# Hybrid decoder trunk on eight cores: x tiles of blocks 0 to 2 transposed by VectorE and DMAs instead of TensorE

### What does this kernel compute?

```python
xbc = jax.nn.silu(causal_depthwise_conv(xbc, conv_w[i], conv_b[i]))
x_ssm, b_ssm, c_ssm = jnp.split(xbc, [...], axis=-1)
...
xdt = x * dtc[..., None]
decay_to_end = jnp.exp(a_cs[:, :, -1:] - a_cs).astype(dtype)
states = jnp.einsum("bclgn,bclgep->bcgepn", bc, xdt * decay_to_end[..., None])
...
def step(h, inp):
    s_c, d_c = inp
    return h * d_c[..., None, None] + s_c, h
```

### What does the change do?

In blocks 0 to 2 the x tiles are no longer transposed by TensorE. VectorE transposes each tile within its 32x32 blocks (`turn`, into xt); when a group's four tiles are there, 16 DMAs of 64 KB on the SyncE queue carry the blocks to their partitions (`turn_out`, into xp); VectorE multiplies by the weights in place (`xdd_scale`), ScalarE makes the high part, and GpSimd, not VectorE, the low part. B tiles, and all of block 3, keep TensorE's transposes. The channels of a group come out in another order, which the addition to the state puts right. The state's matmuls move from 4 to 6 slots behind the group's last projection (5 for the last group of block 2).

```diff
-            due[i + 2, "tr"] = [("cb", g) if t == "C" else ("tr", b, g, t)]
-            if b < LAST:
-                due[i + 2, "parts"] = [("bt_parts", b, g) if t == "B" else ("xdd_parts", b, g, t)]
+            if b == LAST or t == "B":
+                due[i + 2, "tr"] = [("cb", g) if t == "C" else ("tr", b, g, t)]
+            if b < LAST and t == "B":
+                due.setdefault((i + 2, "parts"), []).append(("bt_parts", b, g))
+            elif b < LAST:
+                due[i + 1, "turn"] = [("turn", b, g, t)]
                 if t == GT - 1:
-                    due[i + 4, "group state"] = [("state_mm", b, g, t), ("state", b, g)]
+                    due[i + 7, "turn_out"] = [("turn_out", b, g)]
+                    for n in range(2):
+                        pair = (2 * n, 2 * n + 1)
+                        due.setdefault((i + 3 + n, "parts"), []).extend(
+                            [("xdd_scale", b, g, a) for a in pair] + [("xdd_parts", b, g, a) for a in pair])
+                    last_group = (b, g) == (LAST - 1, GROUPS - 1)
+                    due[i + (5 if last_group else 6), "group state"] = [("state_mm", b, g, t), ("state", b, g)]
...
# SyncE
+                elif kind == "turn_out":
+                    b, g = args
+                    sp.wait_ge(turned.sem, turned.at(b, g, GT - 1))
+                    if group_before(b, g, 1):
+                        sp.wait_ge(state_psum.sem, state_psum.at(*group_before(b, g, 1), GT - 1))
+                    for a in range(BLOCKS_IN):
+                        for r in range(BLOCKS_IN):
+                            src = xt[strip(a)].rearrange("p (c r) t i -> p c r (t i)", r=BLOCKS_IN)
+                            sp.dma_start(xp[strip(r), :, chunk(a)], src[:, :, r]).then_inc(turn_in[a].sem, 16)
...
# GpSimd
+                elif kind == "xdd_parts":
+                    b, g, a = args
+                    pool.wait_ge(xdd_hi_done.sem, xdd_hi_done.at(b, g, a))
+                    for c in range(0, NC, 2):
+                        part = (slice(None), slice(c, c + 2), chunk(a))
+                        last = pool.tensor_tensor(xdd_lo[part], xp[part], xdd_hi[part].bitcast(F32), ALU.subtract)
+                    last.then_inc(xdd_lo_done.sem, 1)
...
# VectorE
+                elif kind == "turn":
+                    b, g, t = args
+                    dve.wait_ge(silu_done.sem, silu_done.at(b, g, t))
+                    if t == 0 and group_before(b, g, 1):
+                        for arrived in turn_in:
+                            dve.wait_ge(arrived.sem, arrived.at(*group_before(b, g, 1)))
+                    dve.transpose(xt[:, :, t], conv_dst(b, g, t)[:].rearrange("p (n i) -> p n i", i=STRIP))\
+                        .then_inc(turned.sem, 1)
+                elif kind == "xdd_scale":
+                    b, g, a = args
+                    part = by_turn(xp[:, :, chunk(a)])
+                    of = w_tok[b % 2][:, :, g * HG:(g + 1) * HG].rearrange("p c (t h) -> p c t h", h=HT)
+                    weight = of[:, :, :, a * STRIP // HD].unsqueeze(3).to_broadcast([P, NC, GT, STRIP])
+                    dve.wait_ge(turn_in[a].sem, turn_in[a].at(b, g))
+                    dve.tensor_tensor(part, part, weight, ALU.mult).then_inc(xdd_scaled.sem, 1)
-                elif kind == "xdd_parts":
-                    b, g, t = args
-                    dve.wait_ge(xdd_hi_done.sem, xdd_hi_done.at(b, g, t))
-                    dve.tensor_tensor(xdd_lo[:, :, chunk(t)], by_chunk(xdd[X_TRS.index(args) % 2]),
-                                      xdd_hi[:, :, chunk(t)].bitcast(F32), ALU.subtract).then_inc(xdd_lo_done.sem, 1)
```

More of the change, by code:

```diff
@@ L76 @@
 STRIP = 32
+TURNS = T // STRIP
+BLOCKS_IN = P // STRIP
 STATE_BANK = (4, 5)
@@ L216, in make_schedule @@
             order.append((consumer[slot[0]],) + slot[1:])
+        order += due.get((i, "turn_out"), []) + due.get((i, "turn"), [])
         order += due.get((i, "parts"), []) + due.get((i, "state"), []) + after.get(slot, [])
@@ L362, in build @@
         c_ch = [sb(f"c_ch{s}", [P, OWN]) for s in range(2)]
+        bt_at = base[0]
         bt = [sb(f"bt{s}", [P, T]) for s in range(2)]
@@ L371, in build @@
         p_lo = sb("p_lo", [P, PLE // P, OWN], F32R, at=xdd_at + 2 * KB)
+        xt = sb("xt", [P, TURNS, GT, STRIP], at=bt_at)
+        assert base[0] - bt_at >= 8 * KB
         own_at = base[0]
@@ L377, in build @@
         yt = sb("yt", [P, GC])
-        cbs = [sb(f"cbs{s}", [P, OC, P]) for s in range(2)]
+        base[0] += 2 * KB
         xdd_hi = sb("xdd_hi", [P, NC, GC], F32R, at=own_at)
         xdd_lo = sb("xdd_lo", [P, NC, GC], F32R, at=own_at + 8 * KB)
+        xp = sb("xp", [P, NC, GC], at=own_at + 8 * KB)
         assert base[0] - own_at >= 16 * KB
         late_at = base[0]
+        cbs = [sb(f"cbs{s}", [P, OC, P], at=late_at + (6 + s) * KB) for s in range(2)]
         y_out = sb("y_out", [P, OC, DM])
@@ L479, in build @@
         x_in = [sig(f"x_in{c}", BLOCKS, 16) for c in range(NC)]
+        turn_in = [sig(f"turn_in{a}", stages("turn_out"), 16 * BLOCKS_IN) for a in range(BLOCKS_IN)]
         acs_out = semaphore("acs_out")
@@ L542, in build @@
         conv_done = sig("conv_done", CONVS)
+        turned = sig("turned", stages("turn"))
+        xdd_scaled = sig("xdd_scaled", stages("xdd_scale"))
         xdd_full = sig("xdd_full", [s for s in stages("tr") if s[2] != "B"])
@@ L637, in chunk, with strip, by_turn @@
             return slice(c * P, (c + 1) * P)
+        def strip(n):
+            return slice(n * STRIP, (n + 1) * STRIP)
+        def by_turn(ap):
+            return ap.rearrange("p c (t i) -> p c t i", i=STRIP)
         def reader(stage):
@@ L884, in _ @@
                         if before >= 0 and CONVS[before][2] != "C":
-                            act.wait_ge(tr_psum.sem, tr_psum.at(*CONVS[before]))
+                            done = tr_psum if CONVS[before][0] == LAST or CONVS[before][2] == "B" else turned
+                            act.wait_ge(done.sem, done.at(*CONVS[before]))
                             if CONVS[before][2] == "B" and CONVS[before][0] == LAST:
@@ L903, in _ @@
                 elif kind == "xdd_parts":
-                    b, g, t = args
-                    act.wait_ge(xdd_full.sem, xdd_full.at(b, g, t))
-                    if t == 0 and group_before(b, g, 1):
+                    b, g, a = args
+                    act.wait_ge(xdd_scaled.sem, xdd_scaled.at(b, g, a))
+                    if a == 0 and group_before(b, g, 1):
                         act.wait_ge(state_psum.sem, state_psum.at(*group_before(b, g, 1), GT - 1))
-                    act.activation(xdd_hi[:, :, chunk(t)], by_chunk(xdd[X_TRS.index(args) % 2]), ACT.Copy)\
+                    act.activation(xdd_hi[:, :, chunk(a)], xp[:, :, chunk(a)], ACT.Copy)\
                         .then_inc(xdd_hi_done.sem, 1)
@@ L912, in _ @@
                     act.wait_ge(tr_psum.sem, tr_psum.at(b, g, t))
+                    if g == 0:
+                        for arrived in turn_in:
+                            act.wait_ge(arrived.sem, arrived.at(LAST - 1, GROUPS - 1))
                     if g >= 2:
@@ L1197, in _ @@
                     if n >= 2:
[L1198 to L1208, removed]
+                        dve.wait_ge(state_psum.sem, state_psum.at(*X_TRS[n - 2]))
@@ new lines, in _ @@
+                    nw = NC - 1
+                    if g and t == 0:
+                        dve.wait_ge(y_diag_psum.sem, y_diag_psum.at(g - 1, OC - 1))
+                    cols = chunk(t)
+                    for c in range(OC):
+                        ps = src[:, PC + c]
+                        dve.tensor_tensor(heads(xdt[:, c, cols]), ps, per_head(tok_dt[:, c, hh], HD), ALU.mult)
+                        dve.tensor_tensor(heads(xsk[:, c, cols]), ps, per_head(dskip[:, hh], HD), ALU.mult)
@@ L1229, in _ @@
                     st = state[:, g]
+                    into, add = st, add[:]
+                    if b < LAST:
+                        into = st.rearrange("p (t a i) -> p a t i", a=BLOCKS_IN, i=STRIP)
+                        add = add.rearrange("p (a t i) -> p a t i", a=BLOCKS_IN, i=STRIP)
                     if b == 0:
-                        dve.tensor_copy(st, add[:]).then_inc(state_new.sem, 1)
+                        dve.tensor_copy(into, add).then_inc(state_new.sem, 1)
                     else:
@@ L1234, in _ @@
                                                ALU.mult))
-                        dve.tensor_tensor(st, st, add[:], ALU.add).then_inc(state_new.sem, 1)
+                        dve.tensor_tensor(into, into, add, ALU.add).then_inc(state_new.sem, 1)
                     dve.wait_ge(state_new.sem, state_new.at(b, g))
@@ L1600, in _ @@
                     b, g, t = args
-                    pe.wait_ge(xdd_lo_done.sem, xdd_lo_done.at(b, g, t))
+                    pe.wait_ge(xdd_lo_done.sem, xdd_lo_done.at(b, g, BLOCKS_IN - 1))
                     pe.wait_ge(bt_lo_done.sem, bt_lo_done.at(b, g))
```

### What did one profiled run look like?

One profiled execution on the slowest core, in us unless ns is written; L12 is line 12 of the kernel. 1 busy time (PEld: TensorE's weight loads), 2 busy tenths in 40 slices (PEclk: granted clock), 3 DMA queues, 4 the chain that ended last, 5 costly groups with the idle time before them and its releaser, 6 DMA issues.

```text
span 866.1 us, 13720 instructions; the slowest of 8 cores (862.3 to 866.1 us)
## 1 busy us (share of the span) xinstructions
PE 842.0 (97%) x5122; PEld 721.0 (83%) x5122; DVE 622.9 (72%) x1118; ACT 508.9 (59%) x754; POOL 295.0 (34%) x350
## 2 busy tenths in 40 slices
PE   5999999999999999999999999999999999999996
PEld 4778878888887888887887889888898989999884
DVE  4868998656977756987759748847964847756565
ACT  6586665775655776656655565646365535455464
POOL 2737881000320000220136418824960896000001
PEclk9999999999999999999999999999999999999999
DMA  8776557777555787554573763682465345675652
GB/s 271 225 235 182 159 164 227 222 250 208 156 147 161 199 284 186 159 161 137 143 203 110 220 179 100 174 286 88 129 220 177 120 147 170 180 250 191 192 172 73
DMA packets 50898, 157.19 MB, mean 181 GB/s; under 512 B 4848, under 2 KB 13456, under 8 KB 50832
## 3 DMA queue, kind: packets, MB, share of 16 engines
q1 hardware_dynamic: 48480, 148.94, 57.5%
q10 hardware_dynamic: 2352, 7.37, 2.7%
HBM read 144.72 MB, written 11.57 MB: 180 GB/s over the span
## 4 chain that ended last, share of the span: by engine, by line
PE 82%; DVE 8%; ACT 4%; issue 2%; DMA 2%; SPq 0%; ACTq 0%; DVEq 0%
PE bank L1423 25%; PE bank L1425 24%; PE bank L1424 24%; PE bank L1588 3%; DVE conv_out L1182 2%; DMA w_again<-in_units 1%; DMA xin<-in_x 1%; DVE m L1252 1%; PE bank L1622 1%; PE bank L1651 1%; PE bank L1535 1%; PE bank L1640 1%; ACT conv_out L889 1%; ACT L895 1%; ACT cbuf L888 1%
## 5 line engine op out<-in xcount | busy, mean ns | idle before, releaser
L1423 PE MATMUL bank<-h_hi,w_hi 128*128 128x512 f32 (+2 forms) x920 | 336.1, 365 | 2.2 <-ACT zps L960 1.8
L1425 PE MATMUL bank<-h_hi,w_lo 128*128 128x512 f32 (+2 forms) x920 | 329.5, 358 | 0.0
L1424 PE MATMUL bank<-h_lo,w_hi 128*128 128x512 f32 (+2 forms) x920 | 328.7, 357 | 0.0
L753 POOL TENSOR_TENSOR w_lo<-w_raw,w_hi 128x256 fp32r<-128x256 f32 x288 | 247.4, 892 | 205.0 <-ACT w_hi L799 204.9
L1423 PEld LDWEIGHTS bank<-h_hi,w_hi 128*128 128x128 f32 x920 | 174.3, 190 | 28.3 <-ACT zps L960 2.0
L1425 PEld LDWEIGHTS bank<-h_hi,w_lo 128*128 128x128 f32 x920 | 174.2, 189 | 25.7
L1424 PEld LDWEIGHTS bank<-h_lo,w_hi 128*128 128x128 f32 x920 | 174.6, 190 | 22.6
L1182 DVE SCALAR_TENSOR_TENSOR conv_out<-cbuf,par,conv_out 128x512 f32<-128x512 f32 x160 | 128.5, 803 | 69.6 <-ACT conv_out L889 64.2
L799 ACT ACTIVATE w_hi<-w_raw 128x1024 fp32r<-128x1024 f32 x114 | 119.8, 1056 | 63.6 <-DMA w_raw<-in_units 59.4
L762 POOL TENSOR_TENSOR h_lo<-xch,h_hi 128x256 fp32r<-128x256 f32 x48 | 42.2, 899 | 236.4 <-ACT h_hi L834 236.4
L895 ACT ACTIVATE conv_out<-conv_out,par 128x512 f32<-128x512 f32 x80 | 57.7, 722 | 91.1 <-DVE conv_out L1186 90.8
(11 more groups left out here) (236 smaller groups left out, 1247.1 us busy)
## 6 DMA issues: line engine op xcount, KB each, us to landing
w_raw<-in_units SPq DMA_DIRECT2D x114, 512.0 KB, 3.7
w_again<-in_units SPq DMA_DIRECT2D x60, 512.0 KB, 4.9
w_lo<-lo_scratch SPq DMA_DIRECT2D x60, 512.0 KB, 6.1
lo_scratch<-w_lo SPq DMA_DIRECT2D x20, 512.0 KB, 6.0
xch<-in_x_channels SPq DMA_DIRECT2D x12, 512.0 KB, 7.7
xrows<-in_x ACTq DMA_DIRECT2D x12, 512.0 KB, 7.6
m<-acs_scratch SPq DMA_DIRECT2D x8, 512.0 KB, 9.8
xin<-in_x SPq DMA_DIRECT2D x4, 512.0 KB, 7.6
```

Of the source, the lines that this page charges most:

```text
L753: last = pool.tensor_tensor(w_lo[s][:, part], w_raw[s][:, part], w_hi[s][:, part].bitcast(F32), ALU.subtract)
L1423: pe.matmul(dst, lh, rh, start=start, stop=False)
L1424: pe.matmul(dst, lh, rl, start=False, stop=False)
L1425: return pe.matmul(dst, ll, rh, start=False, stop=stop)
```

### How long did it take before?

| | before |
|---|---|
| time, median of 3 runs | 867.67 us (867.46 to 868.38) |
| profiled execution, time / span of its slowest core | 867.9 / 866.1 us |
| spans of the eight cores | 862.3 to 866.1 us |
| TensorE busy (PE) | 842.0 us, 97% |
| VectorE busy (DVE) | 622.9 us, 72% |
| ScalarE busy (ACT) | 508.9 us, 59% |
| GpSimd busy (POOL) | 295.0 us, 34% |
| the chain that ended last | PE 82%, DVE 8%, ACT 4% |

### What was predicted before the run?

TensorE was taken to bound the kernel where the change acts. Gains of 3 us in block 0 and 12 us in blocks 1 and 2, less a 3 us wait, gave 12 us: 855.5 us, 8 times in 10 between 846 and 867.

### Did it help?

Change in run time: +10.4%.

| | before | after |
|---|---|---|
| time, median of 4 runs | 868.02 us (867.46 to 978.56) | 961.25 us (947.89 to 961.96) |
| ratio of the means, the 978.56 us left out | | 1.104, 95% interval 1.092 to 1.116 |
| profiled execution, span of its slowest core | 866.1 us | 960.0 us |
| TensorE busy / idle in that span | 842.0 / 24.1 us | 869.4 / 90.6 us |
| VectorE, ScalarE, GpSimd busy | 622.9, 508.9, 295.0 us | 618.1, 505.5, 357.0 us |

The kernel became 10% slower. VectorE and ScalarE have no more work in total than before, GpSimd has, as it got the low parts. TensorE has less to do and is both idle longer and busy longer. From the page of the profile after: its first line, the slices of TensorE and of its granted clock, and the chain that ended last.

A forecast was written before the change was run, and what follows sets the result against it.

The forecast's parts named there:

- TensorE bounds blocks 0 to 2: TensorE, busy for all 55 and 60 us of two stretches there, sets the time, so work leaving it saves its full price.
- The 21.6 us for 48 tiles' transposes: Work leaving TensorE in blocks 0 to 2: four transposes per tile cost 0.45 us net, times 48 tiles.
- the slots between transpose and multiply cover the DMAs: 16 DMAs per group add 1 MB to queues 63 to 74% busy; their time should be hidden before the multiply.
- VectorE's new operation: The 32x32 transpose of each tile, replacing one VectorE operation, estimated at 0.7 us, the price of the multiply from PSUM.
- The multiply was expected to slow down: Reading SBUF beside GpSimd's work, it helps fill VectorE in block 0; only some 3 of 7.2 us expected there.
- VectorE's room in blocks 1 and 2: VectorE busy 40.96 of 60 us and GpSimd nearly idle, so some 12 of 14.4 us come through.
- GpSimd's part: GpSimd gets 96 operations of about 0.9 us, 86 us in all, and VectorE is slower while it works.
- 3 us of waiting: The last group of block 2 has one slot less, so a 3 us wait was subtracted from the gain.
- The way named for the other side: TensorE waits 2.5 us in each of 12 groups, 30 us lost against 21.6 gained, 876 us; chance of slower 0.16.

### Why was the prediction wrong?

The prediction was 855.5 us (846 to 867) with 0.76 for faster. The kernel took 961.25 us in the median and 947.89 us in its shortest execution, against 868 us before: 80 to 93 us were lost. There are two causes of about the same size, and a third, smaller one.

- The main cause is the move of the transposed blocks between partitions. It is 16 DMAs per group that SyncE issues one behind the other, 0.60 us each and 11.18 us for a group in the trace, and VectorE, in order, can't overwrite their source before the last has landed. It stands there for 31.5 us in 8 waits, ScalarE and then TensorE behind it. Without these DMAs the kernel took 911.35 us, 37 to 50 us less; with them, but the one instruction that waits moved a slot later, 923.25 us.
- The second is VectorE's order: the change put the weighting multiply behind the convolution's taps. With the DMAs left out, the multiplies put ahead of the taps again brought 911.35 down to 875.73 us, 36 us less.
- The third is GpSimd's new work: with the low part of scaled x given back to VectorE besides, 862.47 us.

Point by point:

- That TensorE bounds blocks 0 to 2, and that what leaves it is worth its price if the others keep up: right for the kernel before. The 21.6 us for 48 tiles' transposes, read from the distance of matmul starts, were never had in full. The best arrangement tried (no DMAs, multiply ahead of the taps, low part on VectorE) took 862.47 us, 6 us under the kernel before, and it leaves out the move between partitions that the result needs. In its trace 21.6 us saved stand against 10.6 us more idle time of TensorE (34.7 less 24.1) and 4.8 us of slower work (825.2 us busy less 820.4). That the whole move to VectorE and DMAs can win here is not shown.
- That the slots between transpose and multiply cover the DMAs, which put them into the sum at nothing: the step that failed. It was argued from the DMA engines' share and the bytes (1 MB more per group on engines 63 to 74% busy), and the bytes count for little here: the same bytes in 4 DMAs per group, each kept on its partitions, took 919.89 us, at most 8.5 us over the kernel without them and 28 to 41 us under the one with 16. The trace before had SyncE's issues of single DMAs (0.33 and 0.43 us), and none of them was multiplied by 16. For the multiply the slots nearly suffice: it waited 4.3 us in all once the first transpose had been moved. What was overlooked is that the next group's first transpose waits too, and for all 16.
- Not seen at all: the multiply's new place in VectorE's order. Before, ScalarE's high part waited 28 us for it in all; without the DMAs it waited 104.8 us, 24 waits of 4.4 us, and the next tile's copy out of PSUM waited with it. With the multiplies ahead of the taps these waits were 15.3 us. With the DMAs in place ScalarE's wait could be taken away too, by moving the high and low parts a slot later, but TensorE then waited for GpSimd's low parts instead (50.7 us) and the time didn't move from 923 us. So the 36 us of this cause are shown without the DMAs only.
- VectorE's new operation: 0.7 us were estimated, 701 ns were measured. The multiply was expected to slow down, as it now reads SBUF. It took 666 ns over the whole changed kernel, where none of the 48 met GpSimd at work, and 1047 ns between 50 and 150 us in the run without DMAs and with the multiplies ahead, where some did. VectorE's room in blocks 1 and 2 was read from one stretch, with 40.96 of 60 us busy; the stretches on both sides of it had 46.80 and 48.46.
- GpSimd's part was seen in kind. Its 96 operations took 67.5 us, not 86. They cost 13 us without the DMAs and with the multiplies ahead (875.73 against 862.47 us). In the changed kernel giving them back to VectorE took the time to 944.24 us, 4 us under its shortest execution and 17 us under its median, so more than 4 us is not shown there. By itself GpSimd's work would have left little of the gain.
- For the last group of block 2 the prediction took 3 us of waiting; TensorE waited 7.4 us there for the low part.
- The way named for the other side, VectorE in order behind late DMAs, convolutions late, banks not freed, is what happened, but it was sized at 30 us. That is under a third of what it cost on core 4, which ended after 942.4 us of the profiled execution: 65.5 us of idle time and 32.4 us of slower work. It counted 2.5 us per group; TensorE's waits for a bank alone are 55.8 us on core 2, the slowest, 18 waits of 3.1 us mean. And it counted a hole only once: behind a 4.50 us hole the granted clock was 0.50, and matmuls started 0.42 us apart instead of 0.22.

The Trainium skill's page "DMA: Bandwidth & Descriptors", section "Rules for kernel authors", says that many small transfers should be coalesced into one large one. The trace agrees: with 4 DMAs of 256 KB in place of 16 of 64 KB the time fell by 28 to 41 us, though that run left out the move between partitions as well.

That VectorE's operations with two sources in SBUF are slower while GpSimd works is seen in the taps: 752 ns where GpSimd did nothing, 845 ns where it split weights, 1043 ns where it had the low parts too. The Trainium skill's page "GPSIMD Engine Reference", section "1. Specifications", says that GpSimd's SBUF interfaces are shared with VectorE and contended by instructions with two SBUF inputs. The trace agrees with that rule.

### What carries over to other kernels?

A wait on a queue is sized by the number of its DMAs times the issue time of one, taken from the trace, and only then by bytes; and the reader that waits longest may be the one that wants to overwrite the source. When stages are put elsewhere in an engine's order, ask for each engine what now stands behind them: here a multiply put behind 2.4 us of taps held up ScalarE, and behind ScalarE's wait stood the copy that frees TensorE's bank. Where TensorE is full, a hole of some microseconds in it costs about half as much again as its length (on core 4, 65.5 us idle and 32.4 us slow), since the clock that is granted behind it is lower. And the spans and clocks of all cores are to be compared before a loss is put down to a change: on core 2 some 17 us of it were a lower clock in block 3, which the change doesn't touch.

### What did the runs show of the hardware?

- A DMA of 64 KB between partitions of SBUF takes 0.60 us to issue on SyncE (585 ns at least), more than most issues of 512 KB weight loads beside it (0.33 to 0.45 us); with 256 KB in four times the pieces, kept on their partitions, it is 0.66 us. It lands 2.2 us after its issue (median), the one of 256 KB 5.9 us.
- A 32x32 block transpose of a 128x512 float32 tile by VectorE takes 701 ns between 50 and 150 us, where GpSimd is busy for 71 of 100 us, and 704 ns over the run. It isn't slowed by GpSimd: the 6 of 48 that ran beside its work took 698 ns. The first two taps of a tile took 1091 ns beside it and 752 ns without it.
- GpSimd's own subtraction of 128x256 elements took 734 ns in the low parts and 884 ns in the weight splits of the same run.
- In one execution of the changed kernel the granted clock of core 2 was 0.81 between about 534 and 681 us, with TensorE always busy, while core 4 was granted 1.00.
